# Where the norm chains, the weight splits and the head maxima stand in a generated order (two transformer blocks, one core)

### Which function is being tuned?

```python
for i in range(DEPTH_2):
    a = _rmsnorm(h, g_mix_pre[i])
    if i % N_MIXERS == 0:
        m = _chunked_gmlp(a, ...)
    else:
        m = _diff_attention(a, ...)          # 8 heads, each a difference of two softmaxes
    h = h + _rmsnorm(m, g_mix_post[i])
    f = _sqrelu_mlp(_rmsnorm(h, g_ffn_pre[i]), f_w_up[i], f_w_down[i])
    h = h + _rmsnorm(f, g_ffn_post[i])
    gate = jax.nn.sigmoid(_rmsnorm(h, g_ple_pre[i]) @ ple_w_gate[i] + ple_b_gate[i])
    e = gate * (p[i] @ ple_w_proj[i])
    h = h + _rmsnorm(e, g_ple_post[i])
```

### What does the change do?

Five edits to the generator, and two engines' programs follow them.

1. In `post_norm_part` the mean of the first half is an item of its own (`first_mean`) that DVE runs when the first half comes; with the second half the last stats (`rsqrt_of_first`) stand in front of `gained`, and in the PLE (where no bank is given) `gained` waits for no squares.
2. `get_ahead` puts one split more (three for two) in front of the chain of tile 1, and `hand_on` one more behind its `rsqrt`, whose subtraction POOL does in DVE's place. That happens at five seams: gMLP to MLP 0, MLP 0 to PLE 0, PLE 0 to qkv, attention to MLP 1, MLP 1 to PLE 1. A product and a load now wait for the mark of the engine that made the split.
3. `find_scale` has a queue of its own, `scales_later`, with later due times. Where a seam is `late` (PLE 0 to qkv) the scaled rows of tile 0 come two ticks later.
4. In `attend_diff` a head's `diff_scores` stand in front of the `join` of the head before.
5. From the start of `qkv_rest` to the first epilogue of `attn_out` (`one_later`) a slot is split into anew one release later, or when its product is next (`split_wanted`).

```diff
+    def get_ahead():
+        if between_stages[0]:
+            ahead[0] = 3
+            advance()
+    def hand_on():
+        if between_stages[0]:
+            if len(splits) < min(len(released) + SPLIT_SLOTS, len(stream)):
+                split_next("pool")
+            ahead[0] = afterwards[0]
-    def stage_ends():
+    def stage_ends(late=0):
         between_stages[0] = True
+        ahead[0], afterwards[0] = 2, 2 if late else 1
     def release(item):
-        released.append((item.on("pe"),))
+        if last_use:
+            released.append(last_use.pop())
+        (last_use if one_later[0] else released).append((item.on("pe"),))
         advance()
+    def split_wanted(n):
+        if len(splits) <= n and last_use:
+            released.append(last_use.pop())
+            advance()
...
+        elif late:
+            defer(lambda: scaled_rows(0), 2)
+            defer(lambda: scaled_rows(1), 2)
...
-        defer(find_scale, (6 if t == 1 else 5) + late)
+        defer(find_scale, 8 - t + t * late, scales_later)
...
     def post_norm_part(t, half, source, mark, bank, gain, then):
+        both = parts.setdefault(t, [])
+        if both and t == 1:
+            get_ahead()
+        tmp, freed = temps.take()
...
         ss, a = square_sum(source, mark)
...
+        if bank is None:
+            v = gained(mark)
+        if not both:
+            m0 = stat()
+            add("first_mean", to=m0, source=ss, ready=(a,))
+        else:
+            r = stat()
+            p, _ = rsqrt_of_first(r, both[0][3], (ss, a))
+            if t == 1:
+                hand_on()
         if bank is not None:
-            banks.give(bank, v)
+            v = gained(a)
...
+            if i < len(heads):
+                scored[i] = diff_scores(*heads[i])
             if 0 <= i - 1 < len(heads):
                 joined[i - 1] = join(*scored.pop(i - 1), heads[i - 1][0])
-            if i < len(heads):
-                scored[i] = diff_scores(*heads[i])
...
+        def split(it):
+            if it.engine == "pool":
+                on.wait_ge(signal["split.act"], it.n + 1)
+                pool.tensor_tensor(it.lo, it.source, it.hi.bitcast(F32), ALU.subtract).then_inc(signal["split.pool"], 1)
```

More of the change, by code:

```diff
@@ L201 @@
     "load": (), "gain": (), "fetch": (), "store": (), "region": (),
-    "split": ("act", "dve"), "product": ("pe",), "turn": ("pe", "act", "dve"), "lift": ("pe", "act"),
-    "square": ("act",), "rsqrt": ("dve", "pool"), "rows": ("dve",), "gained": ("dve",),
+    "split": ("act", "dve", "pool"), "product": ("pe",), "turn": ("pe", "act", "dve"), "lift": ("pe", "act"),
+    "square": ("act",), "rsqrt": ("dve", "pool"), "first_mean": ("dve",), "rows": ("dve",), "gained": ("dve",),
     "add_normed": ("dve",), "add_half": ("dve",), "add_whole": ("dve",), "glu_gate": ("act",), "glu_up": ("dve",),
@@ L294, in tick @@
         done[0] -= COLS
-        for item in later:
-            item[0] -= 1
-        while later and later[0][0] <= 0:
-            later.popleft()[1]()
+        for line in (later, scales_later):
+            for item in line:
+                item[0] -= 1
+            while line and line[0][0] <= 0:
+                line.popleft()[1]()
         ticks[0] += 1
@@ L304, in flush @@
     def flush():
-        while later:
-            later.popleft()[1]()
-    loads, splits, released = [], [], []
+        for line in (later, scales_later):
+            while line:
+                line.popleft()[1]()
+    loads, splits, released, last_use, one_later = [], [], [], [], [False]
     begun, between_stages = [0], [False]
@@ L436, in go @@
             advance()
-            item = add("product", split=splits[b.at[j]].on("dve"), bank_freed=freed, first=j == 0, last=j == b.pieces - 1,
+            split_wanted(b.at[j])
+            item = add("product", split=splits[b.at[j]].mark, bank_freed=freed, first=j == 0, last=j == b.pieces - 1,
                        to=held[b, t][0:n, 0:b.n],
@@ L486, in products_by_feature @@
                     cols = slice(f * P, (f + 1) * P)
-                    item = add("product", split=splits[b.at[j]].on("dve"), bank_freed=freed if j == i == 0 else (),
+                    item = add("product", split=splits[b.at[j]].mark, bank_freed=freed if j == i == 0 else (),
                                first=j == i == 0, last=j == b.pieces - 1 and i == per - 1,
@@ L512, in rsqrt_of_halves, with rsqrt_of_first @@
         return item.on("pool"), (m, item.on("dve"))
+    def rsqrt_of_first(o, m0, last):
+        m = stat()
+        item = add("rsqrt", sums=[last], n_means=order.count["first_mean"], m0=m0, m=m, to=o, half=minus_half[:, 0:1])
+        return item.on("pool"), (m, item.on("dve"))
     def settle(t, half):
@@ L531, in pre_norm @@
         if t == 0:
-            stage_ends()
+            stage_ends(late)
         def scaled_rows(half):
@@ L602, in post_norm_part, with gained @@
     def post_norm_part(t, half, source, mark, bank, gain, then):
-        ss, a = square_sum(source, mark)
-        tmp, freed = temps.take()
-        v = add("gained", to=tmp[:, 0:COLS], source=source, gain=gain.ap(P, half * COLS, COLS),
-                ready=(a, gain.mark()), freed=freed).on("dve")
+        both = parts.setdefault(t, [])
+        if both and t == 1:
+            get_ahead()
+        tmp, freed = temps.take()
+        def gained(*ready):
+            v = add("gained", to=tmp[:, 0:COLS], source=source, gain=gain.ap(P, half * COLS, COLS),
+                    ready=(*ready, gain.mark()), freed=freed).on("dve")
+            if bank is not None:
+                banks.give(bank, v)
+            if both:
+                gain.done(v)
+            return v
+        ss, a = square_sum(source, mark)
+        if bank is None:
[8 more added lines that the diff above has]
+                hand_on()
         if bank is not None:
-            banks.give(bank, v)
-        parts.setdefault(t, []).append((half, tmp, v, (ss, a)))
-        if len(parts[t]) < 2:
+            v = gained(a)
+        if not both:
+            both.append((half, tmp, v, m0))
             return
-        both = parts.pop(t)
-        r = stat()
-        p, _ = rsqrt_of_halves(r, [x[3] for x in both], EPS)
-        gain.done(v)
-        both.sort(key=lambda x: x[0])
+        both = sorted([parts.pop(t)[0][0:3], (half, tmp, v)], key=lambda x: x[0])
         def add_to_h(half):
-            _, tmp, v, _ = both[half]
+            _, tmp, v = both[half]
             done = add("add_normed", to=h[t][:, HALVES[half]], part=tmp[:, 0:COLS], scale=r, ready=(p, v)).on("dve")
@@ L2365, in norm_heads @@
             dve.tensor_tensor(it.to, it.to, it.gain, ALU.mult).then_inc(signal["norm_heads.dve"], 1)
-        work = {"split": split, "turn": turn, "rsqrt": rsqrt, "rows": rows, "turn_columns": turn_columns,
+        work = {"split": split, "turn": turn, "rsqrt": rsqrt, "first_mean": first_mean, "rows": rows, "turn_columns": turn_columns,
                 "columns_split": columns_split, "diagonals": diagonals, "gate_silu": gate_silu, "residual": residual,
```

49 lines of the change are left out of this document (31 added, 18 removed).

### What did one profiled run look like?

The page is one execution under the profiler, slowest core; times in us unless marked ns, Lnnn a source line. Parts: engine busy times, 40 slices in busy tenths (PEclk is TensorE's granted clock), DMA queues, the critical chain, the costliest instruction groups (busy, mean ns, idle before and its releaser), DMA issues.

```text
span 1316.1 us, 18714 instructions
## 1 busy us (share of the span) xinstructions
PE 1246.2 (95%) x7425; PEld 1069.1 (81%) x7425; DVE 786.2 (60%) x1242; ACT 655.0 (50%) x1025; POOL 85.6 (7%) x134
## 2 busy tenths in 40 slices
PE   7999999997999999999998999999799779999997
PEld 7999998585777799988786998887576467998875
DVE  5565554377666756544667665537676447665455
ACT  6454434454554645443655554435465436554434
POOL 3000001031000000000100000001003210000000
PEclk9999999898999999999999999999898789999999
DMA  8675555262334647655755555647453226556542
GB/s 233 180 235 164 186 180 150 82 195 80 97 121 154 205 138 231 194 181 162 237 179 172 188 184 179 214 151 206 144 193 109 83 64 208 177 172 206 185 141 81
DMA packets 112615, 218.52 MB, mean 166 GB/s; under 512 B 7314, under 2 KB 12450, under 8 KB 112400
## 3 DMA queue, kind: packets, MB, share of 16 engines
q1 hardware_dynamic: 111248, 214.62, 51.6%
q0 software_dynamic: 1280, 2.71, 1.4%
HBM read 216.22 MB, written 1.08 MB: 165 GB/s over the span
## 4 chain that ended last, share of the span: by engine, by line
PE 79%; DVE 9%; ACT 5%; issue 3%; DMA 2%; POOL 1%; DVEq 0%; POOLq 0%; SPq 0%; ACTq 0%
PE bank L1728 25%; PE bank L1730 25%; PE bank L1729 25%; DVE weights_lo L2013 3%; PE bank L1739 2%; ACT weights_hi L1844 2%; ACT prob L1985 1%; ACT prob L1918 1%; DMA weights_raw<-in_ple_w_proj 1%; ACT squares L1863 1%; PE bank L1818 1%; DVE h L2071 1%; DVE row L2031 1%; DVE prob L2341 1%; DMA h<-in_x 0%
## 5 line engine op out<-in xcount | busy, mean ns | idle before, releaser
L2013 DVE TENSOR_TENSOR weights_lo<-weights_raw,weights_hi 128x1024 fp32r<-128x1024 f32 (+1 forms) x396 | 468.4, 1198 | 327.2 <-ACT weights_hi L1844 326.2
L1844 ACT ACTIVATE weights_hi<-weights_raw 128x1024 fp32r<-128x1024 f32 (+1 forms) x396 | 402.3, 1033 | 320.6 <-PE bank L1730 284.8
L1728 PE MATMUL bank<-x_t_hi,weights_hi 128*128 128x256 f32 (+1 forms) x1088 | 309.8, 285 | 1.8 <-DVE weights_lo L2013 1.8
L1730 PE MATMUL bank<-x_t_hi,weights_lo 128*128 128x256 f32 (+1 forms) x1088 | 307.6, 283 | 0.0
L1729 PE MATMUL bank<-x_t_lo,weights_hi 128*128 128x256 f32 (+1 forms) x1088 | 307.2, 282 | 0.0
L1728 PE MATMUL bank<-weights_hi,x_t_hi 128*128 128x512 f32 (+3 forms) x584 | 242.6, 415 | 24.0 <-DVE weights_lo L2013 17.3
L1729 PE MATMUL bank<-weights_lo,x_t_hi 128*128 128x512 f32 (+3 forms) x584 | 232.5, 398 | 0.0
L1730 PE MATMUL bank<-weights_hi,x_t_lo 128*128 128x512 f32 (+3 forms) x584 | 231.0, 396 | 0.0
L1728 PEld LDWEIGHTS bank<-x_t_hi,weights_hi 128*128 128x128 f32 x1088 | 205.4, 189 | 2.7 <-DVE weights_lo L2013 2.2
L1729 PEld LDWEIGHTS bank<-x_t_lo,weights_hi 128*128 128x128 f32 x1088 | 205.8, 189 | 0.1
L1730 PEld LDWEIGHTS bank<-x_t_hi,weights_lo 128*128 128x128 f32 x1088 | 205.2, 189 | 0.0
(11 more groups left out here) (300 smaller groups left out, 1320.4 us busy)
## 6 DMA issues: line engine op xcount, KB each, us to landing
weights_raw<-in_ffn_w_in SPq DMA_DIRECT2D x80, 512.0 KB, 4.6
weights_raw<-in_f_w_up SPq DMA_DIRECT2D x64, 512.0 KB, 4.2
weights_raw<-in_f_w_down SPq DMA_DIRECT2D x64, 512.0 KB, 4.7
weights_raw<-in_ffn_w_out SPq DMA_DIRECT2D x44, 512.0 KB, 4.6
weights_raw<-in_w_in SPq DMA_DIRECT2D x32, 512.0 KB, 3.8
weights_raw<-in_b_w_qkv SPq DMA_DIRECT2D x24, 512.0 KB, 4.7
weights_raw<-in_a_w_in SPq DMA_DIRECT2D x16, 512.0 KB, 5.1
weights_raw<-in_ple_w_gate SPq DMA_DIRECT2D x16, 512.0 KB, 4.4
```

What stands on the lines that cost most here:

```text
L1728: pe.matmul(it.to, sh, mh, start=it.first and i == 0, stop=False)
L1730: last = pe.matmul(it.to, sl, mh, start=False, stop=it.last and end)
L1844: act.activation(it.hi, it.source, ACT.Copy).then_inc(signal["split.act"], 1)
L2013: dve.tensor_tensor(it.lo, it.source, it.hi.bitcast(F32), ALU.subtract).then_inc(signal["split.dve"], 1)
```

### What were the times without the change?

| what | value |
|---|---|
| median of three runs | 1313.42 us (1311.89 to 1313.71) |
| the profiled execution | 1317.88 us |
| its span in the trace | 1316.1 us |
| mean clock granted to PE | 0.976 |
| busy share: PE, DVE, ACT, POOL | 95%, 60%, 50%, 7% |
| read from memory | 216.22 MB, 165 GB/s over the span |

### What did the forecast say?

PE, busy 1246.2 of 1316.1 us, bounds the kernel; an order can win only its 70 us of standing and lower-clock losses. Terms sum to 20.6 us: 1317.88 to 1297.3 profiled, 1292.8 against the median; range 1281 to 1308.

### What happened to the run time?

The edit saved 1.4% of the run time.

| | us |
|---|---|
| before, median of 4 runs (range) | 1312.66 (1311.85 to 1313.71) |
| changed, median of 4 runs (range) | 1294.65 (1287.82 to 1298.51) |
| ratio, 95% interval | 0.9857 (0.9813 to 0.99) |
| predicted | 1293.0 (1281 to 1308) |
| profiled execution, span: before, changed | 1316.1, 1286.1 |

The kernel became 18.0 us faster, 1.4%. The forecast was 20.6.

What follows compares the result with a forecast made beforehand.

Steps and rivals of the forecast that it cites:

- gMLP to MLP 0: Seam where PE waited 2.87 us for a split's lower part; forecast gain 1.6 us, 3.5 if POOL's split blocks nothing.
- MLP 0 to PLE 0: Seam where PE waited 2.30 us for a split's lower part; that wait goes, gain 1.6 us, 2.8 without POOL blocking DVE.
- PLE 0 to qkv: Seam where `gained` ends 1.7 us sooner and POOL's split holds `h`; gain 4.0 us, 6.5 without the hold.
- attention to MLP 1: Seam where PE waited 1.89 us for a lower part; POOL holds up a late `row`; gain 0.5 us, otherwise 2.3.
- MLP 1 to PLE 1: Seam with the same steps as MLP 0 to PLE 0; gain 1.7 us, 2.8 without POOL blocking DVE.
- attention, group 0: Maxima before the join cut two heads from 6.71 to 5.5 us; gain 6.0 us including 2 of clock, bounds 2 and 8.5.
- attention, group 1: Waits for value rows and last rows shrink 18%, an ACT split no longer delays squares; gain 4.5 us, bounds 1 and 10.
- POOL's price: Time of a POOL split's subtraction at 1024 columns: 2.37 us expected, bounds 1.22 and 3.66.
- The block: At the five seams, DVE's `h` or `row`, reading two buffers, stands for as long as POOL's split runs, about 2.4 us.
- The rival in which the block decides nothing: POOL's split does not hold up DVE at the five seams: 8.5 us more gain, 29 us, 1284.3 us; chance 0.20.
- the sign that the wait for a lower part is gone: Expected in the changed profile: PE's waits for splits' lower parts vanish at four seams.
- The rival in which the attention gives 3 us: POOL's scaling and difference behind the join decide, so attention gains 3 for 10.5 us; total 9 us, 1304; chance 0.18.

### Why was the prediction right, step by step?

The forecast's terms against the two profiles of the changed kernel:

| term | forecast | measured | of it less standing of PE |
|---|---|---|---|
| gMLP to MLP 0 | 1.6 | 2.0, 2.0 | 1.4, 1.4 |
| MLP 0 to PLE 0 | 1.6 | 0.0, 0.0 | -0.4, -0.4 |
| PLE 0 to qkv | 4.0 | 4.5, 3.7 | 2.3, 1.4 |
| attention, group 0 | 6.0 | 6.9, 7.4 | 4.2, 4.6 |
| attention, group 1 | 4.5 | 4.6, 5.4 | 3.8, 4.1 |
| attention to MLP 1 | 0.5 | 0.6, 0.6 | 0.3, 0.3 |
| MLP 1 to PLE 1 | 1.7 | 2.8, 2.8 | 1.1, 1.1 |
| ffn2 and gMLP | 0 | 0.6, -0.5 | 0.6, -0.5 |
| together | 19.9 | 22.1, 21.4 | 13.4, 12.1 |

The 0.7 us at the end lie behind the last matmul, and came: from its end to the span's end it is 7.2 us before and 6.5 after.

The sum came out, but not as it was made up. Of its 19.9 us, 3.2 were the clock's, 2 in group 0 and 1.2 in group 1; the other 16.7 were worked out from chains and waits, and so were to be less standing. Measured are 13.4 and 12.1 of standing; the other 8.7 and 9.3 us are the same matmuls taking less time, all but about 1.2 of it in the four stretches in which the clock rose. That one error made up for the other is luck. In the attention the mechanism gave what was worked out; at the five seams it gave 4.8 and 3.8 us of standing for 9.4.

- **POOL's price** was estimated at 2.37 us from two rows of an eighth and a quarter of the size. It is 2.36 to 2.41 where POOL began first and 2.89 where DVE did.
- **The block.** That `h` or `row` stands for as long as POOL reads was taken from one event; it is now seen at all five seams, where an `h` or a `row` takes 2.45 to 2.87 us, and a second split holds up a second one. At attention to MLP 1 the split of a turned row, which reads a bank and one buffer, ran beside POOL's split and kept its 0.68 us. The rival in which the block decides nothing fell. The Trainium skill ("SBUF — State Buffer", section "Who interferes with whom") says of the shared port pair that whoever issues first holds it for the whole instruction; the traces agree in both directions, DVE 1.7 to 2.1 us longer beside POOL, POOL 0.5 us longer beside DVE. What the forecast didn't draw from it is that a split on DVE would have done no worse.
- **MLP 0 to PLE 0** is the step that failed outright. The first wait went as worked out, and at the next product 2.0 us were won (the forecast's own times, 901.35 and 899.6, give 1.75). But the forecast followed the seam only as far as that product; the power of `find_scale` was moved past seven transfers in POOL's queue, and the forecast counted SP's queue but not POOL's.
- **PLE 0 to qkv** came out at its number by the clock: 1.4 to 2.3 us of standing went for 4.0, in which the forecast counted no clock. The forecast had POOL's split hold `h`, but its sum had no wait of PE for the lower part that POOL makes, and that is 2.02 and 1.62 us. So the sign that the wait for a lower part is gone failed at this seam.
- **MLP 1 to PLE 1** seems undersized by 1.1 us, but its standing fell by 1.1 for the 1.7 counted. The other 1.7 are the clock: from 1274 to 1290 of the kernel before it was 0.89, and the forecast counted no clock outside the attention. In the changed kernel it is 1.00 there, in both profiles.
- **Group 0** won 0.9 to 1.4 more than said: two heads take 5.30 us for the 5.5 worked out, standing fell by 4.2 to 4.6 for 4.0, and with the clock at its upper level through the window 2.7 us came back for the 2 counted.
- **Group 1** has 3.8 to 4.1 us less standing for the 3.3 worked out, and 0.8 to 1.3 of clock for 1.2. The rival in which the attention gives 3 us fell: it gave 11.5 and 12.8, and PE's wait for the turned differences went from 2.0 us to 0.9.
- **The clock.** The range allowed for it in the attention alone. The first block became 2.8 to 7.2 us shorter without any edit, 2.6 to 5.1 of it by the clock. That is nearly as large as the largest term, and part of what makes the runs of the changed kernel differ by up to 10.7 us, where the forecast took 2.6 us as what can be told from no change.

### What carries over to other kernels?

Before moving a split, or any two-input DVE work, to POOL, look at what DVE does in the same microseconds: beside DVE work that reads two buffers the engines take turns, and the work saved on DVE comes back as standing. Follow every item that a change moves through each queue it is now behind, POOL's transfers too, until PE has passed two or three products, since a wait that is removed often shows up at the next link. When PE's order is the same in two kernels, compare the n-th matmuls: that gives each stage its own number from one profile. Then take PE's busy time off each stage: what an order can win is the time for which PE stands, and a change in the busy time of the same matmuls is mostly the clock. A forecast that adds up both has to say how much of each it means.

### What did the runs show of the hardware that was not expected?

A small transfer costs POOL 0.54 to 0.74 us of its own queue, and a row of them held a power of 0.57 us for 2.8 us. The granted clock falls to half at different places in different executions of one kernel: the stretch of group 1 took 64.77 and 68.18 us in two profiles of the same code, the first block 400.5 to 407.7 us over all these kernels with one order.
